# S5 branch of a hybrid streaming encoder: the skip term added by VectorE instead of through a table of diagonal blocks

## The chip, the cores and the metric

The kernel is one program on one core of a Trainium2 chip. The metric is the device time of an execution in microseconds; a kernel's time is the median of its runs. Shapes are written as partitions x elements.

## The reference, cut to what matters

One layer of an encoder runs over 256 prompt frames and 8 streams of 16 frames, 384 tokens of width 1024. A normalised input is projected to `u` (512 wide, the S5 branch), q, k, v, g and two gates. The S5 branch is a diagonal state-space model: 32 groups of 16 channels, each driving 64 complex states. Its output has a term that skips the states, `d_skip` times `u`, one factor for each channel:

```python
    y = (jnp.einsum('blgp,gjp->blgj', x_re, c_re.astype(f32))
         - jnp.einsum('blgp,gjp->blgj', x_im, c_im.astype(f32))
         + d_skip.astype(f32).reshape(S5_GROUPS, S5_GROUP) * uf)
    y = y.reshape(bsz, seq_len, S5_WIDTH)
    z = jax.nn.gelu(y)
    out = z * jax.nn.sigmoid(z @ w_glu.astype(f32) + b_glu.astype(f32))
```

A retention branch, a merge of both, and a mixture of 32 experts follow. All of it is computed by the kernel.

## The kernel before, in words

**Engines and order.** Each engine has its own instruction stream, written out by hand: `block.tensor` (PE), `scalar` (ACT), `vector` (DVE), `gpsimd` (POOL), `sync` (SP, which issues nearly all DMAs). Each stream runs in order; semaphores tie them. On ScalarE, VectorE and GpSimd the helper `run` makes each instruction signal and then waits for it, so that instructions of one engine don't overlap. The eight PSUM banks are handed out by `turn(name, bank)`: TensorE waits until the bank's last user has freed it (`frees=`), and without a bank given, the banks 0, 1, 2, 3, 7 are taken in rotation. `multiplied(eng, name)` waits until TensorE has filled a bank, `copied(eng, name)` until it is freed.

**The S5 stage** (about 40 to 155 us). Time is cut into chunks of `LC` = 4 frames, 96 chunks in all. State pairs are handled in 16 groups (`NST`), four for each a = 0..3, and each a also stands for 128 of the 512 channels.

- `u_chunks` (L609) multiplies u, with banks 0, 6, 4, 7 for c = 0..3. ScalarE's `u_out(c)` copies it in 16 pieces (L1147) into `U`, by chunk, and ends with a copy of one column into `stat` (L1148) that frees the bank.
- `b_transposes` (L460) brings the input matrices B into place over banks 1 to 3; ScalarE's `b_out` (L1172) copies them. Products g = 6 and 7 wait for copies g = 3 and 4, which ScalarE makes behind `u_out(0)`, `u_out(1)` and `decays(0)`.
- `within_chunks(a)` builds, in bank a, the table of how an input acts on an output within a chunk, 128x512: first the identity times the table `toep` (L573), then 64 small products (L579) on top. ScalarE's `toep_out(a)` (L1160) copies the bank over `toep`.
- `chunk_inputs(a)` (L563, banks 5 and 6) makes the inputs of the scan, VectorE's `states(a)` runs the scan over chunks (L1521 to L1541), and frees banks 5 and 6 with its first two instructions (L1521).
- `y_sum(a)` (L597, bank 4) adds both parts to y; `z_out(a)` on ScalarE (L1165, L1166) applies gelu from the bank into `zT` and frees it.

The skip term comes in through `toep`: GpSimd fills it with the identity's columns times `d_skip` (L1871), for which ScalarE has laid out `d_skip` by 16 small copies (L1103).

**Around it.** Eighteen products `split_gemm` (L510, j = 0..17, three for each of the panels ("in", 1) to ("in", 6)) run on TensorE in one list, with parts of the S5 stage between them: `chunk_inputs(1)`, `(2)`, `(3)` after j = 0, 1, 3 and `y_sum(0..3)` after j = 2, 4, 6, 9. Each weight panel is split into a high part, cast by ScalarE (`leading_parts`, L1137), and a low part, subtracted by VectorE (`lesser_parts`, L1501); both are needed before its first product. ScalarE copies each product out (L1190, L1192, L1196), and `leading_parts` of ("in", 2) stands right behind `toep_out(3)`. VectorE's order is states(0), lesser_parts(1), states(1), states(2), lesser_parts(2), states(3), lesser_parts(3), lesser_parts(4). SP loads a panel when the last product that read its place is done. GpSimd waits for y(3)'s bank and then loads masks and states of the retention branch (2 MB). Behind all that stand retention (200 to 265 us), gates and output projections (to 430 us) and the experts (to 680 us).

Of the kernel before, what the change touches and what calls it, by code (L numbers as in the profile page):

```python
# [14 lines left out]
T = 3  # L15
NTOK = T * 128
KD = D // 128
S5W = 512
NST = 16
# [19 lines left out]
LC = 4  # L39
# [59 lines left out]
def build(nc, A):  # L99
# [4 lines left out]
    with ctx:  # L104
# [16 lines left out]
        def at(off, *shape, dt=None):  # L121

            n = int(np.prod(shape))
            assert off + n <= WEIGHTS or WEIGHTS <= off and off + n <= WORDS, (off, shape)
            v = mem[0][:, off:off + n] if off < WEIGHTS else mem[1][:, off - WEIGHTS:off - WEIGHTS + n]
            if dt is not None:
                v = v.bitcast(dt)
            return shaped(v, *shape)
# [28 lines left out]
        vecs = keep(76)  # L157
        skips = keep(NST)
        DEAD = keep.next
# [48 lines left out]
        bprod = at(RING * PANEL, 4, NST, LC, 16)  # L208
        factor_tmp = at(W0 + 3072, 2, NST, 2)

        def bt(i, r):
# [106 lines left out]
        def down_loads(n):  # L318
# [16 lines left out]
                 "silu_c x_ssq x_ms x_rstd xn_ready scales1 scales3 prompt_xT prompt_x2T disc_exp expin_ready ang_ready disc_sin rotation_ready zeroed "  # L335
                 "skips_ready bb_ready ct_ready bst_ready bd_ready pq_ready diag_ready u_copied ada_read decay_ready rot_ready scanned h_ready z_ready oT_ready rope_done "
                 "qx_ready kd_ready kz_ready o_ssq o_ms o_rstd og_ready merged x2_ready "
# [44 lines left out]
        def multiplied(eng, name):  # L382

            b, n = turns[name]
            eng.wait_ge(full[b], n)
            return ps[b]
# [66 lines left out]
        def _(pe):  # L453
# [112 lines left out]
            def within_chunks(a):  # L566

                if a == 0:
                    pe.wait_ge(S["pq_ready"], 4)
                    pe.wait_ge(S["bd_ready"], 1)  # L570
                    pe.wait_ge(S["diag_ready"], 4)
                o = turn(("T", a), a)
                mm(o[:, :], ident, toep[:, 4 * a:4 * a + 4, :].rearrange("p q c -> p (q c)"), start=True, stop=False,  # L573
                   skip_group_check=True)
                for q in range(4):
                    i = 4 * a + q
                    for r in range(2):
                        for m in range(LC):
                            ins = mm(o[32 * m:32 * m + 32, 128 * q + 32 * m:128 * q + 128], bd[:, r, i, :],  # L579
                                     pq[:, r, i, 0:LC - m, :].rearrange("p l c -> p (l c)"), start=False,  # L580
                                     stop=q == 3 and r == 1, skip_group_check=True)
                filled(ins, ("T", a))
# [488 lines left out]
        def _(act):  # L1071
# [27 lines left out]
            for t in range(T):  # L1099
                run(A_(sqj, x_in[:, t, :], ACT.Square, accum_out=stat[:, t:t + 1]), "x_ssq")  # L1100
            for q in range(4):
                for m in range(LC):
                    run(cp(skips[32 * m:32 * m + 32, 4 * q:4 * q + 4], vecs[32 * q:32 * q + 32, V_D:V_D + 4]), "skips_ready")  # L1103
            act.wait_ge(S["x_rstd"], 1)
# [37 lines left out]
            def u_out(c):  # L1142

                o = multiplied(act, ("u", c))
                for q in range(4):
                    for m in range(LC):
                        run(cp(U[32 * m:32 * m + 32, 4 * c + q, :], o[32 * q:32 * q + 32, m:NTOK:LC]), "u_copied")  # L1147
                run(cp(stat[:, 60:61], o[:, 0:1]), frees=("u", c))  # L1148

# [8 lines left out]
            def toep_out(a):  # L1158
                o = multiplied(act, ("T", a))
                run(cp(toep[:, 4 * a:4 * a + 4, :].rearrange("p q c -> p (q c)"), o[:, :]), frees=("T", a))  # L1160

            def z_out(a):

                o = multiplied(act, ("y", a))
                run(A_(zT[:, a, :], o[:, 0:NTOK], ACT.Gelu_apprx_tanh), "z_ready")  # L1165
                run(cp(stat[:, 60:61], o[:, 0:1]), frees=("y", a))  # L1166

# [181 lines left out]
        def _(dve):  # L1349
# [161 lines left out]
            def states(a):  # L1511
# [29 lines left out]
                run(nc.vector.tensor_copy(hb[:, a % 2, :, :, NPC:NCH:FRAMES // LC], h0[:, :, 4 * a:4 * a + 4, :]), "h_ready")  # L1541

            states(0)
            lesser_parts(1)
            states(1)
            states(2)
            lesser_parts(2)
            states(3)
            lesser_parts(3)
            lesser_parts(4)  # L1550

            dve.wait_ge(S["tables_in"], 48)
# [264 lines left out]
        def _(pool):  # L1817
# [3 lines left out]
            def bc(v, axis, n):  # L1821
                v = v.unsqueeze(axis)
                shape = list(v.shape)
                shape[axis] = n
                return v.broadcast_to(shape)
# [40 lines left out]
            pool.wait_ge(S["ct_ready"], 2)  # L1866
            pool.wait_ge(S["skips_ready"], 16)
            for g in range(2):
                copied(pool, ("xT", "S", g))
            for q in range(4):  # L1870
                run(tt(toep[:, q::4, :], bc(ident, 1, 4), bc(skips[:, 4 * q:4 * q + 4], 2, 128), MUL), "diag_ready")  # L1871

# [220 lines left out]
```

## Time and profile before

| | us |
|---|---|
| median of 3 runs | 709.09 |
| lowest, highest | 706.4, 711.56 |
| the profiled execution | 711.34 |
| its span in the profile | 709.5 |
| TensorE busy | 633.7 (89%) |
| VectorE busy | 294.9 (42%) |
| ScalarE busy | 199.6 (28%) |
| GpSimd busy | 110.9 (16%) |
| granted TensorE clock, mean | 0.979 |

Engines: PE is TensorE's matmul, PEld its weight load, DVE is VectorE, ACT ScalarE, POOL GpSimd, SP SyncE; PEq, SPq and so on are their sequencers. L12 is line 12 of the kernel. An arrow "<-" before a name in brackets tells what ended an engine's idle time. The granted clock is the share of TensorE's full clock, 2.4 GHz; 0.5 is 1.2 GHz. Matmul records are pipelined, so their durations overlap.

### The profile page before, as it was taken

To read this page: it belongs to the slowest core of one execution; us is meant where nothing else is said; L and a number is where in the kernel's file an instruction comes from. 1 tells how busy PE (TensorE), PEld (TensorE's weight loads), DVE (VectorE), ACT (ScalarE), POOL (GpSimd) and SP (SyncE) were. 2 spreads that over 40 slices of the span, in tenths; PEclk is the share of its full clock that TensorE was granted. 3 is DMA by queue.
4 is the path that set the end of the run, shared out by engine and by line. 5 is a ranking of instruction groups with operands and counts; after the bars stand their busy time and mean duration, and the time that the engine had idled before them with its cause. 6 is when DMAs were issued, how large, how long until landed. Compare 5 with 4: busy or idle time off the path is not lost.

```text
span 709.5 us, 8932 instructions
## 1 busy us (share of the span) xinstructions
PE 633.7 (89%) x3538; PEld 387.2 (55%) x3538; DVE 294.9 (42%) x425; ACT 199.6 (28%) x388; POOL 110.9 (16%) x140
## 2 busy tenths in 40 slices
PE   1779999999999899999999997899999987787884
PEld 0246788876766667677886775443444432232331
DVE  5789796426325667236585536300000000000025
ACT  5469723333334131102003044122122211021111
POOL 6892000020001320001000001202121111121001
PEclk9999999999999999999999999899999999899998
DMA  9942120379755566673530388899999999999962
GB/s 366 427 152 58 78 85 37 119 270 377 256 210 225 188 232 239 251 295 121 236 119 0 120 341 340 327 419 416 419 421 417 420 420 421 423 422 419 353 239 89
DMA packets 30505, 191.00 MB, mean 269 GB/s; under 512 B 5883, under 2 KB 6399, under 8 KB 15232
## 3 DMA queue, kind: packets, MB, share of 16 engines
q1 hardware_dynamic: 20672, 167.50, 59.2%
q0 software_dynamic: 8208, 18.89, 7.4%
q10 hardware_dynamic: 1584, 4.04, 1.4%
q8 instruction: 29, 0.48, 0.3%
q14 instruction: 12, 0.10, 0.0%
HBM read 184.49 MB, written 16.40 MB: 283 GB/s over the span
## 4 chain that ended last, share of the span: by engine, by line
PE 69%; DMA 16%; DVE 5%; SPq 5%; ACT 3%; issue 2%; POOL 0%; DVEq 0%; POOLq 0%; ACTq 0%
PE bank L510 35%; PE bank L856 8%; DMA working<-in_p_up 6%; PE bank L886 5%; DMA working<-in_p_down 4%; DMA weights<-in_p_ada 4%; PE bank L489 2%; PE bank L460 2%; PE bank L609 2%; PE bank L918 2%; SPq L1018 1%; PE bank L519 1%; SPq L1016 1%; PE bank L833 1%; PE bank L597 1%
## 5 line engine op out<-in xcount | busy, mean ns | idle before, releaser
L510 PE MATMUL bank<-parts,parts 128*128 128x512 f32 x1080 | 259.4, 398 | 3.7 <-DVE working L1595 2.0
L510 PEld LDWEIGHTS bank<-parts,parts 128*128 128x128 f32 x1080 | 200.4, 188 | 62.9 <-issue 14.1
L1772 DVE TENSOR_TENSOR working<-working,bank 128x256 f32<-128x256 f32 x16 | 6.7, 422 | 198.0 <-ACT working L1289 198.0
L856 PE MATMUL bank<-weights,working 128*64 128x512 f32 x352 | 78.7, 594 | 11.2 <-DMA weights<-in_p_up 9.9
L856 PEld LDWEIGHTS bank<-weights,working 128*64 128x64 f32 x352 | 28.1, 137 | 59.7 <-issue 49.2
L1501 DVE TENSOR_TENSOR parts<-weights,parts 128x4096 fp32r<-128x4096 f32 (+1 forms) x10 | 40.0, 3999 | 40.2 <-ACT parts L1137 40.1
L886 PE MATMUL bank<-weights,working 128*64 128x512 f32 x176 | 40.4, 597 | 6.6 <-issue 4.2
L856 PE MATMUL bank<-working 128*64 128x512 f32 x160 | 38.5, 632 | 6.5 <-DMA working<-in_p_up 6.5
L1932 POOL DMA_INDIRECT working<-n_rows,working x16 | 16.2, 1013 | 145.1 <-PE bank L833 134.3
L1289 ACT ACTIVATE working<-bank 128x256 f32<-128x256 f32 x16 | 6.2, 385 | 111.5 <-PE bank L856 111.5
L1308 ACT ACTIVATE working<-bank,working 128x512 f32<-128x512 f32 x32 | 20.4, 684 | 58.3 <-PE bank L886 58.3
L1137 ACT CAST parts<-weights 128x4096 fp32r<-128x4096 f32 x9 | 32.6, 3623 | 5.2 <-DMA weights<-in_p_in 3.8
L471 PE MATMUL bank<-weights,working 128*32 128x512 f32 x64 | 12.5, 924 | 20.4 <-DMA weights<-in_p_ada 20.4
L856 PEld LDWEIGHTS bank<-working 128*64 128x64 f32 x160 | 13.6, 145 | 30.7 <-issue 24.3
L886 PEld LDWEIGHTS bank<-weights,working 128*64 128x64 f32 x176 | 13.7, 136 | 26.2 <-issue 22.2
L1487 DVE TENSOR_TENSOR parts<-weights,parts 128x4096 fp32r<-128x4096 f32 x6 | 26.5, 4425 | 0.2
L609 PE MATMUL bank<-working,weights 128*128 128x384 f32 x64 | 22.7, 517 | 3.9 <-ACT working L1123 3.9
L1217 ACT ACTIVATE working<-bank 128x512 f32<-128x512 f32 x12 | 7.2, 599 | 63.7 <-PE bank L510 63.7
L1282 ACT COPY working<-bank 128x512 f32<-128x512 f32 x32 | 17.2, 589 | 27.5 <-PE bank L833 27.5
L1486 DVE CAST parts<-weights 128x4096 fp32r<-128x4096 f32 x6 | 13.8, 2295 | 23.1 <-PE bank L510 16.6
L460 PEld LDWEIGHTS bank<-working 128*128 128x128 f32 (+2 forms) x160 | 17.7, 142 | 9.1 <-issue 6.6
L1938 POOL DMA_INDIRECT expert_rows<-working x15 | 15.0, 1001 | 43.9 <-ACT working L1308 40.5
(289 smaller groups left out, 727.9 us busy)
## 6 DMA issues: line engine op xcount, KB each, us to landing
weights<-in_p_up SPq DMA_DIRECT2D x21, 2048.0 KB, 24.8
weights<-in_p_in SPq DMA_DIRECT2D x11, 2048.0 KB, 9.4
weights<-in_p_down SPq DMA_DIRECT2D x10, 2048.0 KB, 24.5
working<-in_p_up SPq DMA_DIRECT2D x8, 2048.0 KB, 34.3
working<-in_p_ada SPq DMA_DIRECT2D x12, 1024.0 KB, 6.4
working<-in_p_down SPq DMA_DIRECT2D x10, 1024.0 KB, 29.1
weights<-in_p_ada SPq DMA_DIRECT2D x4, 2048.0 KB, 19.1
weights<-in_p_ada SPq DMA_DIRECT2D x4, 1024.0 KB, 6.4
```

The costliest lines, as they stand in the source:

```text
L460: ins = nc.tensor.transpose(o[0:n, off:off + m], piece, ident[0:m, 0:m])
L510: ins = mm(o[:, :], x[:, k, 128 * t:128 * t + 128], w[:, k, lo:lo + 512], start=k == 0 and n == 0, stop=k == kt - 1 and n == 2)
L609: ins = mm(o[n][:, 0:NTOK], wv[:, k, 128 * (c + n):128 * (c + n) + 128], nT[:, k, :], start=k == 0, stop=k == KD - 1)
L856: ins = mm(ps[2 + u][64 * e:64 * e + 64, :], xgT[:, u, k, 64 * e:64 * e + 64], ups[slot][:, e, 512 * k:512 * k + 512], start=k == 0, stop= ...
L886: ins = mm(ps[5 + hf][64 * e:64 * e + 64, :], hT[:, u, k, 64 * e:64 * e + 64], downs[slot][e][:, o_:o_ + 512], start=k == 0, stop=k == 1)
L1137: run(cp(panel_high(key, PANEL, 1), panel(key, PANEL, 1)), "w_high")
L1282: cp(at(B0 + u * 1024 + 512 * c, 512), ps[c][:, :]).then_inc(S["xgT_ready"], 1)
L1308: A_(to[:, 512 * hf:512 * hf + 512], ps[5 + hf][:, :], ACT.Copy, scale=gatecol[:, u, :])\
L1487: run(tt(low, v, high, SUB), ready)
L1501: run(tt(panel_low(key, PANEL, 1)[:, part], panel(key, PANEL, 1)[:, part], panel_high(key, PANEL, 1)[:, part], SUB), "w_split" if hi == PA ...
L1932: nc.gpsimd.indirect_dma_start(out=to, out_offset=None, in_=n2_d, in_offset=ind(ap=index, axis=0), bounds_check=NTOK - 1, oob_is_err=False ...
L1938: nc.gpsimd.indirect_dma_start(out=y_d, out_offset=ind(ap=index, axis=0), in_=of, in_offset=None, bounds_check=2 * NTOK - 1, oob_is_err=Fa ...
```

## The change

The identity product is gone from `within_chunks`; the first small product into each quarter of the bank now starts the sum. `toep` is no longer filled with diagonal blocks but cleared by GpSimd, and `toep_out` copies only the blocks on and above the diagonal, in four pieces of 32 partitions, with 4x128, 4x96, 4x64 and 4x32 elements. `u_out(c)` ends with a copy of the whole bank, 128x384, scaled by `d_skip`, into a new buffer `du[c]` in place of the copy of one column. VectorE adds `du[a]` to the bank of y(a) into `zT` and frees the bank (`skip_added(a)`, at four places of its list), and `z_out` applies gelu in place, waiting for VectorE. ScalarE's 16 small copies of `d_skip` are gone.

```diff
@@ -207,6 +207,8 @@
+        du = [at(2 * PANEL + 3072, NTOK), at(2 * PANEL + 3072 + NTOK, NTOK), modrow[:, 0, 0:NTOK], modrow[:, 2, 0:NTOK]]
@@ -568,16 +570,13 @@
                 if a == 0:
                     pe.wait_ge(S["pq_ready"], 4)
                     pe.wait_ge(S["bd_ready"], 1)
-                    pe.wait_ge(S["diag_ready"], 4)
                 o = turn(("T", a), a)
-                mm(o[:, :], ident, toep[:, 4 * a:4 * a + 4, :].rearrange("p q c -> p (q c)"), start=True, stop=False,
-                   skip_group_check=True)
                 for q in range(4):
                     i = 4 * a + q
                     for r in range(2):
                         for m in range(LC):
                             ins = mm(o[32 * m:32 * m + 32, 128 * q + 32 * m:128 * q + 128], bd[:, r, i, :],
-                                     pq[:, r, i, 0:LC - m, :].rearrange("p l c -> p (l c)"), start=False,
+                                     pq[:, r, i, 0:LC - m, :].rearrange("p l c -> p (l c)"), start=q == 0 and r == 0,
                                      stop=q == 3 and r == 1, skip_group_check=True)
                 filled(ins, ("T", a))
@@ -1098,9 +1097,6 @@
-            for q in range(4):
-                for m in range(LC):
-                    run(cp(skips[32 * m:32 * m + 32, 4 * q:4 * q + 4], vecs[32 * q:32 * q + 32, V_D:V_D + 4]), "skips_ready")
@@ -1145,7 +1141,7 @@
                 for q in range(4):
                     for m in range(LC):
                         run(cp(U[32 * m:32 * m + 32, 4 * c + q, :], o[32 * q:32 * q + 32, m:NTOK:LC]), "u_copied")
-                run(cp(stat[:, 60:61], o[:, 0:1]), frees=("u", c))
+                run(A_(du[c], o[:, 0:NTOK], ACT.Copy, scale=vecs[:, V_D + c:V_D + c + 1]), frees=("u", c))
@@ -1156,14 +1152,17 @@
             def toep_out(a):
-                o = multiplied(act, ("T", a))
-                run(cp(toep[:, 4 * a:4 * a + 4, :].rearrange("p q c -> p (q c)"), o[:, :]), frees=("T", a))
+                o = multiplied(act, ("T", a)).rearrange("p (q c) -> p q c", q=4)
+                act.wait_ge(S["toep_zeroed"], 1)
+                for m in range(LC):
+                    rows = slice(32 * m, 32 * m + 32)
+                    run(cp(toep[rows, 4 * a:4 * a + 4, 32 * m:128], o[rows, :, 32 * m:128]),
+                        frees=("T", a) if m == LC - 1 else None)
 
             def z_out(a):
 
-                o = multiplied(act, ("y", a))
-                run(A_(zT[:, a, :], o[:, 0:NTOK], ACT.Gelu_apprx_tanh), "z_ready")
-                run(cp(stat[:, 60:61], o[:, 0:1]), frees=("y", a))
+                copied(act, ("y", a))
+                run(A_(zT[:, a, :], zT[:, a, :], ACT.Gelu_apprx_tanh), "z_ready")
@@ -1540,14 +1539,23 @@
+            def skip_added(a):
+
+                o = multiplied(dve, ("y", a))
+                run(tt(zT[:, a, :], du[a], o[:, 0:NTOK], ADD), frees=("y", a))
+
             states(0)
             lesser_parts(1)
             states(1)
+            skip_added(0)
             states(2)
             lesser_parts(2)
+            skip_added(1)
             states(3)
             lesser_parts(3)
+            skip_added(2)
             lesser_parts(4)
+            skip_added(3)
@@ -1864,11 +1872,9 @@
             pool.wait_ge(S["ct_ready"], 2)
-            pool.wait_ge(S["skips_ready"], 16)
             for g in range(2):
                 copied(pool, ("xT", "S", g))
-            for q in range(4):
-                run(tt(toep[:, q::4, :], bc(ident, 1, 4), bc(skips[:, 4 * q:4 * q + 4], 2, 128), MUL), "diag_ready")
+            run(nc.gpsimd.memset(toep, 0.0), "toep_zeroed")
```

## Rows read from the trace of the kernel before

**Rows 1.** The page, busy time by engine: us, share of the span, instructions.

```profile
PE 633.7 (89%) x3538; PEld 387.2 (55%) x3538; DVE 294.9 (42%) x425; ACT 199.6 (28%) x388; POOL 110.9 (16%) x140
```

**Rows 2.** The chain that ended last, 52 to 104 us: start, length, what.

```profile
66.11 1.27 PE bank L460 x8
67.38 0.86 PE bank L573 x2
...
77.74 1.05 PE bank L573 x2
...
80.66 5.77 PE bank L510 x24
...
93.78 1.76 PE bank L563 x16
95.53 5.60 PE bank L510 x24
101.14 2.12 PE bank L597 x96
```

**Rows 3.** ScalarE in order of time: start, length, line, operation, idle time before.

```profile
55.07 4.16 ACT L1147 COPY working<-bank 32x96 f32<-32x96 f32 x16
...
77.33 1.82 ACT L1160 COPY working<-bank 128x512 f32<-128x512 f32 x3
80.80 0.59 ACT L1160 COPY working<-bank 128x512 f32<-128x512 f32 x1 [1.65 <-PE bank L579]
...
110.62 3.62 ACT L1137 CAST parts<-weights 128x4096 fp32r<-128x4096 f32 x1 [0.90 <-DMA weights<-in_p_in]
```

**Rows 4.** ScalarE by line and shape: busy us, mean ns of one, idle time before.

```profile
L1147 ACT COPY working<-bank 32x96 f32<-32x96 f32 x64 | 14.7, 230 | 2.0
...
L1207 ACT COPY working<-bank 128x384 f32<-128x384 f32 x8 | 3.8, 480 | 1.9 <-PE bank L460 1.7
...
L1160 ACT COPY working<-bank 128x512 f32<-128x512 f32 x4 | 2.3, 587 | 1.7 <-PE bank L579 1.6
...
L1165 ACT ACTIVATE weights<-bank 128x384 f32<-128x384 f32 x4 | 2.0, 492 | 1.6 <-PE bank L597 1.6
...
L1148 ACT COPY working<-bank 128x1 f32<-128x1 f32 x4 | 0.6, 159 | 0.1
...
L1308 ACT ACTIVATE working<-bank,working 128x512 f32<-128x512 f32 x32 | 20.4, 684 | 58.3 <-PE bank L886 58.3
...
L1282 ACT COPY working<-bank 128x512 f32<-128x512 f32 x32 | 17.2, 589 | 27.5 <-PE bank L833 27.5
```

**Rows 5.** Busy time by stretch: length, PE, PEld, DVE, ACT, POOL, PEclk, DMA, GB/s.

```profile
36.50:40.40 3.90, 0.01 (x1) 0.00 (x0) 2.75 (x4) 2.49 (x8) 3.66 (x4) 1.00 0.91 387
40.40:45.00 4.60, 4.57 (x9) 2.61 (x10) 4.50 (x4) 4.43 (x6) 4.38 (x4) 0.63 0.03 9
443.60:452.00 8.40, 7.58 (x19) 4.15 (x19) 5.39 (x19) 0.00 (x0) 2.42 (x3) 0.59 0.89 347
```

**Rows 6.** TensorE in order of time, 24 to 66 us.

```profile
30.61 3.31 PE L471 MATMUL bank<-weights,working 128*32 128x512 f32 x16 [2.65 <-DMA weights<-in_p_ada]
...
40.43 12.25 PE L609 MATMUL bank<-working,weights 128*128 128x384 f32 x32 [3.93 <-ACT working L1123]
...
53.83 10.49 PE L609 MATMUL bank<-working,weights 128*128 128x384 f32 x32
```

**Rows 7.** VectorE in order of time, around lesser_parts(1) and states(1).

```profile
85.15 4.43 DVE L1501 TENSOR_TENSOR parts<-weights,parts 128x4096 fp32r<-128x4096 f32 x1 [4.20 <-ACT parts L1137]
89.61 1.94 DVE L1521 TENSOR_TENSOR working<-working,bank 128x768 f32<-128x768 f32 x2
91.59 0.56 DVE L1522 TENSOR_TENSOR working<-working 128x384 f32<-128x384 f32 x1
```

**Rows 8.** GpSimd in order of time, the filling of toep.

```profile
47.56 8.90 POOL L1871 TENSOR_TENSOR working<-working 128x512 f32<-128x512 f32 x4
```

**Rows 9.** The panel ("in", 6): its issue, cast, lesser part, product, and DMA then.

```profile
163.63 0.33 SPq L965 DMA_DIRECT2D weights<-in_p_in x1
...
174.31 3.62 ACT L1137 CAST parts<-weights 128x4096 fp32r<-128x4096 f32 x1 [1.30 <-issue]
...
178.04 4.43 DVE L1501 TENSOR_TENSOR parts<-weights,parts 128x4096 fp32r<-128x4096 f32 x1 [7.01 <-ACT parts L1137]
...
186.11 5.82 PE L510 MATMUL bank<-parts,parts 128*128 128x512 f32 x24
...
170.00:175.00 5.00, 5.00 (x26) 3.20 (x25) 0.99 (x2) 2.57 (x3) 0.00 (x0) 1.00 0.97 397
```

More of the change, by code:

```diff
@@ L157, in build @@
         vecs = keep(76)
-        skips = keep(NST)
+        keep.next += NST
         DEAD = keep.next
@@ L335, in build @@
                  "silu_c x_ssq x_ms x_rstd xn_ready scales1 scales3 prompt_xT prompt_x2T disc_exp expin_ready ang_ready disc_sin rotation_ready zeroed "
-                 "skips_ready bb_ready ct_ready bst_ready bd_ready pq_ready diag_ready u_copied ada_read decay_ready rot_ready scanned h_ready z_ready oT_ready rope_done "
+                 "toep_zeroed bb_ready ct_ready bst_ready bd_ready pq_ready u_copied ada_read decay_ready rot_ready scanned h_ready z_ready oT_ready rope_done "
                  "qx_ready kd_ready kz_ready o_ssq o_ms o_rstd og_ready merged x2_ready "
```

## The prediction

> **What bounds the kernel now.** I read the engines' busy time first: TensorE works 89% of the span, the others 42% or less [rows 1]. So a change that takes work from TensorE can pay and one that gives work to ScalarE (28%) looks free. The average hides that, in the stage that is edited, ScalarE is full. Next comes the chain of waits over this stage [rows 2]. The reader is to see that from 53.2 to 66.1 us the chain runs over ScalarE (its copies of u, L1147), and from 66.1 us over TensorE without a gap: transposes, then four rounds of identity product (L573) and 64 small products (L579), then `split_gemm` j = 0 (L510) at 80.66, j = 1, the scan inputs `chunk_inputs(2)` (L563) at 93.78 and j = 2 at 95.53. Third, ScalarE in order of time [rows 3]: behind `u_out(3)` come three `toep_out` back to back from 77.33; only the fourth waits (1.65 us) for its product. So ScalarE is here just 2 us ahead of TensorE.
>
> Who waits for these copies is in the code. `turn` without a bank takes 0, 1, 2, 3, 7 in rotation, and the only such turn before j = 0 is that of ("ada", 0). So j = 0 takes bank 1, which holds `("T", 1)`: it can't start before `toep_out(1)` is done. In the trace that is at 77.33 + 2 x 0.61 = 78.55, and TensorE comes at 80.66: 2.1 us of slack.
>
> **The change part by part.**
>
> *TensorE.* Four identity products go, two records each. The first takes 0.86 and the last 1.05 of the chain [rows 2], the two between them 0.89 and 1.06 there: 3.86 us. Nothing is added; the flag `start` on other products costs nothing, for the instruction stays the same.
>
> *ScalarE, du.* Each of four `u_out` ends with a scaled copy of 128x384 from a bank in place of a copy of 128x1. The latter takes 159 ns; a 128x384 activation with constant scale takes 492 ns, and a scale read from memory adds 684 - 589 = 95 ns at 128x512 [rows 4]. So 587 ns, 0.43 more each. Bounds: 0.32 (480 ns as a plain copy) and 0.44 (598).
>
> *ScalarE, toep_out.* One copy of 128x512 (587 ns) becomes four of 32 partitions, with 512, 384, 256 and 128 elements. Partitions don't matter much (32x96 takes 230 ns, which is 480 for 128x384 less 288 elements at 0.87 ns, about what 480 to 587 for 128 more elements gives). I take 587 + 480 + 373 + 258 = 1.70 us, the third by one more step of 107, the fourth from 32x96 plus 32 elements at 0.87 ns. Each is followed by a wait for itself, seen as 0.02 to 0.03 us between copies: 1.79 us in place of 0.61. Bounds: 1.7 without gaps, and 2.4 if every piece cost a whole copy. The Trainium skill, "ScalarE: Activation LUTs", section What ACT_TABLE_LOAD costs, says that back-to-back activations overlap by about 93 ns, with 186 ns fixed and 0.833 ns an element; by it, an estimate, the four would take 1.44 us and the sum below would be 0.7 lower. The trace doesn't agree here: the sixteen copies of L1147, 230 ns each, take 4.16 us [rows 3], 260 ns apart, so nothing overlaps and the row decides.
>
> *When TensorE is ready for j = 0.* BT transposes at 66.11 wait for a ScalarE copy that now stands behind two du: + 0.86. Then - 3.86 in all: 80.66 + 0.86 - 3.86 = 77.66.
>
> *When bank 1 is free.* toep_out(0) starts at 77.33 + 4 x 0.43 = 79.05; two of 1.79 end at 82.63; with 0.05 for the semaphore j = 0 starts at 82.68. That is 2.0 later than 80.66: the 3.86 us are lost, and TensorE stands idle for 5.0 us.
>
> *TensorE's clock after that gap.* [rows 5] show it: TensorE does nothing from 36.5 to 40.4 and the granted clock then is 0.63 on average over 40.4 to 45 (its levels are 2.4 GHz, 1, and 1.2 GHz, 0.5). What that costs shows in two halves of one job [rows 6]: the first 32 products of L609 take 12.25 us, the same 32 later 10.49. So 1.8 us; counted by the clock, (1 - 0.63) x 4.6 = 1.7. From 443.6 to 452 the mean is 0.59, which is (1 - 0.59) x 8.4 = 3.4 us lost. Between a gap of 5.0 us with dense work behind it and these two, the first is nearer; I charge 1.7 us, with bounds 0 and 3.4. A page's rule beside it: the Trainium skill, "TensorE: Matmul & The Clock Gate", section The HAM clock gate, says that the throttled level is the default and that activity releases it. By this rule the sum has the 1.7, and without it would be 1.7 lower; the trace agrees by its two stretches below full clock, 0.63 and 0.59.
>
> *The second path from toep_out.* All four end at 79.05 + 7.16 = 86.21. `leading_parts(("in", 2))` (3.62) ends at 89.85, `lesser_parts(1)` on VectorE (4.43) at 94.3, before 89.6 [rows 7]. Behind it stand the products of `states(1)` that free the banks of `chunk_inputs(2)`: free at 95.3 and 96.3, which before were 91.6 at the latest. TensorE alone would come there at 93.78 + 2.0 + 1.7 = 97.5. So this path is hidden by 1.2 us; were the clock not lost it would be hidden by nothing: TensorE at 95.8 waits until 96.3 for the second half only, in about the time the first takes. If the pieces cost 2.4 us each it ends 2.4 us later and adds about 1.
>
> *VectorE.* Four additions of 128x384 with one bank operand. VectorE's 128x384 takes 0.56 [rows 7]: 2.3 us in all. What they wait for matters more. skip_added(0) stands ahead of states(2) and waits for y(0), at about 103.26 + 3.7 = 107.0; states(2) then starts at 107.6 and frees the banks of chunk_inputs(3) at 109.6. TensorE wants them one `split_gemm` (5.8) after y(0), at 112.8: 3.2 us of slack. states(2) ends at 117, the cast of ("in", 3) [rows 3] at 114.24 + 3.7 = 117.9, so its lesser part isn't held up. skip(2) and skip(3) come behind lesser_parts(3) and (4), which makes ScalarE wait 5 us behind its cast for z_out, with product copies j = 7 and j = 10 behind it; five banks rotate, so TensorE doesn't see it.
>
> *GpSimd.* Four products of 128x512 (8.90 us [rows 8]) become one clearing of the same 2048 words, with no operand to read: at most as long. Whatever VectorE gains from a GpSimd that is done sooner it gains before 63 us, and then it waits for u(3), filled at 64.3 [rows 6], and for the scan inputs at 71: hidden. GpSimd's loads of masks and states wait for y(3)'s bank, which VectorE now frees behind lesser_parts(4), at about 163.4, 8 us later than before. Those 2 MB then run beside the 2 MB panel ("in", 6), issued at 163.6 + 3.7. Its lesser part ended at 182.5 and is wanted at 186.4 [rows 9]: 3.9 us of cover. At the 397 GB/s of that stretch 3.5 MB take 8.8 us, less than the 10.7 us from the panel's issue to its cast before. No cost.
>
> *ScalarE before 25 us.* 16 copies of 32x4 go, but TensorE there waits for the ada panels, the last time at 30.61 [rows 6], and the activations that they delay are done before. Nothing.
>
> **The sum.** - 3.86 + 0.86 + 5.0 (wait for bank 1) + 1.7 (clock) = + 3.7 us. Later stages are released by TensorE's own products, so the shift passes to the end. The profiled execution took 711.3 (span 709.5 and 1.8 around it) and would take 715.0; it stands 2.2 above the median, 709.1, by which I forecast **712.8**.
>
> **Rivals.**
> A. The clock stays up, or falls and recovers inside the gap: + 2.0, so 711.1. For it: TensorE's start in the gap's shadow isn't fixed by any row. Against: both stretches behind idle time cost. Chance 0.25.
> B. A longer time at the lower clock, or dear pieces: + 5.4, so 714.5. For it: the 3.4 us from 443.6 on. Against: dense work follows here. Chance 0.15.
> C. The gain arrives (the other side): ScalarE isn't waited for, and j = 0 starts at 77.66: - 3.0, so 706.1. It decides if bank 1 is free by then, or if j = 0 takes a bank that is. Even with no added cost ScalarE frees bank 1 at 78.55, giving - 2.1. Chance 0.05.
> D. The waits move into the queues: VectorE waiting for y(0) or the panel ("in", 6) arriving late, each after more than its cover of 3.2 and 3.9 us; then every microsecond beyond goes on top. To pass 1% it needs 3.4 beyond the forecast, in all + 7.1 or more: 716.5 or so. Against: the covers above. Chance 0.10.
> My forecast (+ 3, + 4.5) has 0.45.
>
> **The numbers.** About 1% (7.1 us) is what a measurement of this kernel can tell from no change. The runs before spread from 706.4 to 711.6, so a median can be off by 1.5. The range reaches from just under A less that spread to D: 707.5 to 718. Faster by over 1% needs more than C: 0.03. Slower: D and an unlucky part of B, 0.13. Within: 0.84.
>
> **What would show it.** In the changed profile: du about 0.59 us, the four pieces of toep_out together about 1.8; TensorE idle about 5 us before the first L510, released by toep_out(1), that line at about 82.7; a granted clock of 0.5 for some 3 us behind it; chunk_inputs(2) ending at about 99; all later rows of TensorE about 3.7 later. I am wrong if TensorE has no gap before j = 0, if the clock doesn't fall, or if TensorE waits again between 100 and 190 us.

## The result, and the profile after

| | before | after |
|---|---|---|
| median, us | 709.15 (5 runs, 706.4 to 711.56) | 714.44 (5 runs, 713.47 to 715.53) |
| ratio | | 1.0076, 95% interval 1.0046 to 1.0106 |
| the profiled execution | 711.34 | 714.67 |
| its span | 709.5 | 712.8 |
| TensorE busy | 633.7 | 627.8 |

The change makes the kernel 5.3 us slower (3.3 to 7.5 by the interval), within 1%. The forecast was 712.8, 3.7 us more. A second series of the same two kernels gave 1.0108 (1.0076 to 1.0140), medians 717.75 and 708.94. So the sign is clear, and the size lies between 3.3 and 9.9 us by the two intervals.

TensorE of the kernel after in order of time (start, length, line, operation, idle time before it and what ended it), from the second half of the u products to `y_sum(0)`:

```profile
49.74 10.49 PE L608 MATMUL bank<-working,weights 128*128 128x384 f32 x32
60.06 1.47 PE L462 MATMUL bank<-working,weights 128*128 128x128 f32 x12
62.99 1.28 PE L462 MATMUL bank<-working,weights 128*128 128x128 f32 x8 [1.46 <-ACT working L1171]
...
68.03 5.43 PE L578 MATMUL bank<-working,weights 128*32 128x128 f32 x192
78.72 8.37 PE L512 MATMUL bank<-parts,parts 128*128 128x512 f32 x24 [5.26 <-issue]
...
94.28 1.92 PE L565 MATMUL bank<-working 128*128 128x96 f32 x16
95.98 5.82 PE L512 MATMUL bank<-parts,parts 128*128 128x512 f32 x24
101.73 2.19 PE L596 MATMUL bank<-working 128*32 128x96 f32 x96
```

The reader is to see the T products in one block of 192 with no identity product between them, then the gap of 5.26 us ahead of the first `split_gemm`, and that this product takes 8.37 us where its like take 5.8. The wait has no releaser by name ("issue"); the code gives it: the copy of T(1). ScalarE in that stretch, in order of time:

```profile
74.45 0.58 ACT L1144 ACTIVATE working<-bank,working 128x384 f32<-128x384 f32 x1
75.06 7.14 ACT L1159 COPY working<-bank 32x512 f32<-32x512 f32 x16
82.24 3.61 ACT L1133 CAST parts<-weights 128x4096 fp32r<-128x4096 f32 x1
```

And by line and shape (busy us, mean ns of one, idle time before):

```profile
L1159 ACT COPY working<-bank 32x512 f32<-32x512 f32 x4 | 2.3, 576 | 0.1
L1159 ACT COPY working<-bank 32x384 f32<-32x384 f32 x4 | 1.9, 470 | 0.1
L1159 ACT COPY working<-bank 32x256 f32<-32x256 f32 x4 | 1.5, 363 | 0.1
...
L1144 ACT ACTIVATE working<-bank,working 128x384 f32<-128x384 f32 x2 | 1.2, 581 | 0.1
L1159 ACT COPY working<-bank 32x128 f32<-32x128 f32 x4 | 1.0, 258 | 0.1
```

The sixteen pieces of `toep_out` run without a pause, 7.14 us, 1.785 for each four. Eight of them, T(0) and T(1), end at 75.06 + 3.57 = 78.63, and TensorE starts at 78.72. Before, the four copies took 1.82 for three and waited for the last product [rows 3]. The granted clock (the figure ahead of the DMA share) over the end of the gap and the product behind it; in the kernel before it is 1.00 in both stretches:

```profile
77.00:83.00 6.00, 4.28 (x10) 3.44 (x11) 0.32 (x2) 5.62 (x13) 0.00 (x0) 0.54 0.01 3
83.00:88.00 5.00, 5.00 (x25) 4.16 (x25) 2.04 (x1) 3.65 (x3) 0.00 (x0) 0.87 0.00 0
```

Further on there is one more wait that the kernel before doesn't have. `ada_half` multiplies by one of eight 1 MB pieces (in_p_ada) that SP loads in turn with the panels. TensorE's fourth, in order of time:

```profile
179.20 1.06 PE L491 MATMUL bank<-working 128*32 128x512 f32 x8 [1.41 <-DMA working<-in_p_ada]
```

What it hangs on, from the chain that ended last (start, length):

```profile
165.32 13.84 DMA working<-in_p_ada
```

SP's issues of the panel ("in", 6) and of this transfer:

```profile
164.29 0.33 SPq L964 DMA_DIRECT2D weights<-in_p_in  x1
165.32 0.33 SPq L936 DMA_DIRECT2D working<-in_p_ada  x1
```

GpSimd's loads of masks, with the states behind them:

```profile
160.61 1.11 POOL L1885 DMA_DIRECT2D working<-in_c_mask  x2 [107.79 <-DVE weights L1545]
```

The 1 MB piece issued at 165.32 took 13.84 us to land. GpSimd's 2 MB were issued from 160.61 on, 4.7 us ahead of it, and in the kernel before from 155.60 on, 9.1 us ahead. There the like product had no wait; its issue, its product, and the DMA view's row for that one transfer, which ends with the us from issue to landing:

```profile
164.66 0.33 SPq L937 DMA_DIRECT2D working<-in_p_ada  x1
177.07 1.06 PE L489 MATMUL bank<-working 128*32 128x512 f32 x8
working<-in_p_ada SPq DMA_DIRECT2D x1, 1024.0 KB, 12.1
```

So in the kernel before the piece landed at about 176.8, just 0.3 us before TensorE came for it. The transfer became 1.7 us longer, and there was no slack to take it.

**The first 50 us differ too, but not by the change.** In the two first traces TensorE reaches the second half of the u products (L609, after: L608) at 53.83 before and 49.74 after, 4.1 us earlier, so that the spans differ by 3.3 us only. The code up to there is nearly the same. Where the kernels were traced again, the start of each half is:

| trace | first half, start and length | second half | second half to `y_sum(0)` | `y_sum(0)` to the end |
|---|---|---|---|---|
| before | 40.43, 12.25 | 53.83 | 47.24 | 608.4 |
| before, again | 39.10, 12.25 | 52.50 | 47.23 | 608.8 |
| after | 38.03, 10.56 | 49.74 | 51.99 | 611.1 |
| after, again | 38.00, 12.25 | 51.40 | 50.81 | 609.9 |

The early part varies by several microseconds with one and the same code, in part by the clock granted there. That most of the 4.1 us is such variation shows across the kernels below: seven traces with the changed early part start the second half between 49.67 and 53.84, and four with the early part of before between 51.41 and 53.83. The means are 51.5 and 52.6, and the values under 51.4 are all of changed kernels, so that a gain of about a microsecond there isn't excluded. The stage from the second half on repeats to 0.01 us in the kernel before. So this distance is what I compare in all that follows. By it the change costs 4.75 and 3.58 us, and the 1.4 and 1.0 us wait comes on top: 6.2 and 4.6. From the second half to the end it is 7.4 and 4.7 us: the first pair has 1.2 us more behind the wait. From the first product of the panel ("in", 6) to the end, where none of the kernels below was edited, eleven traces have 522.0 to 524.7 us, so 1.2 us there can't be laid to the change.

### The profile page after: what moved, and what is told of

It is laid out like the page before. It is cut to its first block, busy times and chain, and to the rows that moved or that the text cites. A ratio compares the mean times of both kernels' runs of the same rounds, so it can differ in the third digit from the quotient of the medians.

```text
span 712.8 us, 8912 instructions
## 1 busy us (share of the span) xinstructions
PE 627.8 (88%) x3530; PEld 387.2 (54%) x3530; DVE 295.1 (41%) x429; ACT 202.0 (28%) x380; POOL 107.5 (15%) x137
## 4 chain that ended last, share of the span: by engine, by line
PE 68%; DMA 18%; DVE 5%; SPq 3%; issue 3%; ACT 2%; POOL 1%; DVEq 0%; POOLq 0%; ACTq 0%
PE bank L512 34%; PE bank L855 8%; DMA working<-in_p_up 6%; PE bank L885 5%; DMA working<-in_p_down 4%; DMA weights<-in_p_ada 4%; PE bank L491 2%; DMA working<-in_p_ada 2%; PE bank L462 2%; SPq L1015 2%; PE bank L917 2%; PE bank L608 1%; PE bank L521 1%; PE bank L832 1%; PE bank L596 1%
## 5 line engine op out<-in xcount | busy, mean ns | idle before, releaser
L855 PE MATMUL bank<-weights,working 128*64 128x512 f32 x352 | 80.4, 605 | 10.2 <-DMA weights<-in_p_up 8.9
L885 PE MATMUL bank<-weights,working 128*64 128x512 f32 x176 | 40.3, 597 | 6.8 <-issue 4.9
L473 PE MATMUL bank<-weights,working 128*32 128x512 f32 x64 | 9.4, 713 | 22.1 <-DMA weights<-in_p_ada 22.1
L608 PE MATMUL bank<-working,weights 128*128 128x384 f32 x64 | 21.0, 487 | 3.1 <-DVE working L1451 3.1
L1485 DVE CAST parts<-weights 128x4096 fp32r<-128x4096 f32 x6 | 13.8, 2294 | 23.3 <-PE bank L512 16.6
```

Source lines behind the costliest of these rows:

```text
L608: ins = mm(o[n][:, 0:NTOK], wv[:, k, 128 * (c + n):128 * (c + n) + 128], nT[:, k, :], start=k == 0, stop=k == KD - 1)
L855: ins = mm(ps[2 + u][64 * e:64 * e + 64, :], xgT[:, u, k, 64 * e:64 * e + 64], ups[slot][:, e, 512 * k:512 * k + 512], start=k == 0, stop= ...
L885: ins = mm(ps[5 + hf][64 * e:64 * e + 64, :], hT[:, u, k, 64 * e:64 * e + 64], downs[slot][e][:, o_:o_ + 512], start=k == 0, stop=k == 1)
```

## The experiments

Theory 1 was that ScalarE's added work holds bank 1 and then, through its cast, VectorE's list, and that TensorE's clock falls in the gap. The rivals were that TensorE's work counts as such, that VectorE's additions and waits carry the loss, and that the early difference belongs to the change.

### The two kernels again

No edit; 

> The changed kernel, unchanged, beside the others of its group. Theory 1 (ScalarE frees bank 1 late, and TensorE's clock falls behind the gap): TensorE idle 5.3 us before the first split_gemm, that product 8.4 us instead of 5.8, y_sum(0) at the same distance from the second half of the u products as in its first trace (101.80 - 49.74 = 52.1 us). Theory 2 (the 2 us by which TensorE was ahead before that stage is luck of the clock): the two halves of the u products vary between traces, 12.25 or 10.5 us for the first, with the code the same. Ratio to the kernel before 1.005 to 1.011.

> The kernel before, traced once more. Theory 2: the first half of the u products takes 10.5 or 12.25 us by the clock granted there; where it takes 10.5, the span is 2 to 4 us below 709.5, and the difference of the two kernels' spans is 7.4 us, not 3.3. Rival: the early 4 us are an effect of the change (fewer copies on ScalarE, a shorter GpSimd list), then the first half takes 12.2 us again here.

The first half of the u products in the kernel before, from TensorE in order of time:

```profile
39.10 12.25 PE L609 MATMUL bank<-working,weights 128*128 128x384 f32 x32 [2.92 <-DVE working L1452]
```

The same in the changed kernel, with its first `split_gemm` and the late `ada_half`:

```profile
38.00 12.25 PE L608 MATMUL bank<-working,weights 128*128 128x384 f32 x32 [3.07 <-DVE working L1451]
...
80.39 7.18 PE L512 MATMUL bank<-parts,parts 128*128 128x512 f32 x24 [5.28 <-issue]
...
179.28 1.07 PE L491 MATMUL bank<-working 128*32 128x512 f32 x8 [1.00 <-DMA working<-in_p_ada]
```

Changed kernel: 717.75 us, ratio 1.0108 (1.0076 to 1.0140). The gap is there again, 5.28 us. The product behind it takes 7.18 us in place of 8.37, where the kernel before has 5.84, so the clock's part of the loss is 1.3 us here and 2.5 in the first trace. The distance was 50.81, not the 52.1 that I expected, by about that. This trace is of the fastest execution of the six (713.87), so it doesn't show what the others, with a median of 717.75, have more; their mean granted clocks, 0.974 to 0.976, are below its 0.980.

The first half took 12.25 us in the changed kernel too, so its 10.56 doesn't come with the change each time. But the kernel before showed 12.25 again, as the rival said, and with a span of 708.5 all the same; 10.5 was seen in three traces, all of kernels with the changed early part. Within the changed kernel the early part is shown to vary by 1.7 us. The two further kernels that differ from it only behind 60 us, `bank4` and `skips_first` below, start the second half at 49.67 and 52.54.

### Identity products put back

```diff
@@ within_chunks
+                    pe.wait_ge(S["toep_zeroed"], 1)
...
+                mm(o[:, :], ident, toep[:, 4 * a:4 * a + 4, :].rearrange("p q c -> p (q c)"), start=True, stop=False,
+                   skip_group_check=True)
-                                     ..., start=q == 0 and r == 0,
+                                     ..., start=False,
```

> The changed kernel with the four identity products put back, over the cleared table: they add zero, so the result is the same and TensorE has the 3.86 us of work again. Theory 1: that work lies within the time that TensorE waits for ScalarE; idle before the first split_gemm falls from 5.3 to about 1.4 us, the clock stays at 1.00, so the product takes 5.8 instead of 8.4 us: 2 to 2.6 us faster than the changed kernel, about 1.004 against the kernel before. Rival (TensorE's work counts): 3.9 us slower than the changed kernel, ratio 1.013.

TensorE of this kernel, in order of time:

```profile
53.81 10.49 PE L611 MATMUL bank<-working,weights 128*128 128x384 f32 x32
...
82.73 5.81 PE L512 MATMUL bank<-parts,parts 128*128 128x512 f32 x24 [1.13 <-issue]
...
103.18 2.20 PE L599 MATMUL bank<-working 128*32 128x96 f32 x96
```

The granted clock over the same stretches as above:

```profile
77.00:83.00 6.00, 4.87 (x129) 3.67 (x119) 4.37 (x9) 5.53 (x16) 0.00 (x0) 1.00 0.01 3
83.00:88.00 5.00, 5.00 (x23) 4.02 (x22) 0.00 (x0) 4.75 (x9) 0.00 (x0) 1.00 0.01 3
```

715.31 us, ratio 1.0063 (1.0037 to 1.0088), against 1.0076 and 1.0108 of the changed kernel: not slower with four more products; the intervals overlap, so the times alone don't show it faster. The gap shrinks from 5.3 to 1.13 us, the first product takes 5.81 us, and the distance is 49.37: 2.6 and 1.4 us less than the changed kernel's, and 2.13 more than before. So the removed 3.86 us of TensorE's work bring nothing, for they lie in the wait, and the clock's fall adds nearly all of the 1.4 to 2.6. (The fourth `ada_half` waits 1.0 us here too.) What is left is 2.1 us. That this is ScalarE's lateness is the reading so far, and the next kernel tests it.

### Only ScalarE's additions, in the kernel before

The new buffers `du` are as in the change and left out here.

```diff
-                run(cp(stat[:, 60:61], o[:, 0:1]), frees=("u", c))
+                run(A_(du[c], o[:, 0:NTOK], ACT.Copy, scale=vecs[:, V_D + c:V_D + c + 1]), frees=("u", c))
-                o = multiplied(act, ("T", a))
-                run(cp(toep[:, 4 * a:4 * a + 4, :].rearrange("p q c -> p (q c)"), o[:, :]), frees=("T", a))
+                o = multiplied(act, ("T", a)).rearrange("p (q c) -> p q c", q=4)
+                for m in range(LC):
+                    rows = slice(32 * m, 32 * m + 32)
+                    run(cp(toep[rows, 4 * a:4 * a + 4, 32 * m:128], o[rows, :, 32 * m:128]),
+                        frees=("T", a) if m == LC - 1 else None)
```

> The kernel before with only ScalarE's additions: the scaled copies du (which nothing reads) and toep_out in four pieces. Nothing on VectorE or GpSimd changes. Theory 1 (ScalarE's added time is what costs): second half of the u products to y_sum(0) 47.2 + 2.1 = 49.3 us as with the identity products put back, idle 1.1 us before the first split_gemm, no wait at 179 us; 2.1 us slower than the kernel before, ratio 1.003. Rival (VectorE's additions and waits carry the loss): as fast as the kernel before.

Both ends of the distance, and two rows of what TensorE waited for between 55 and 300 us (us in total, times, longest); three more, at the retention stage, are in the other kernels too:

```profile
52.49 10.49 PE L610 MATMUL bank<-working,weights 128*128 128x384 f32 x32
...
101.72 2.19 PE L598 MATMUL bank<-working 128*32 128x96 f32 x96
...
PE bank L461 <- ACT working L1176: 1.3, 1, 1.3
PE bank L511 <- issue: 1.1, 1, 1.1
```

711.23 us, ratio 1.0029 (1.0008 to 1.0049). The distance is 101.72 - 52.49 = 49.23 us, 2.0 more than before, and the waits are about those of the last experiment; the late `ada_half` has none. VectorE's four additions aren't in this kernel, nor is GpSimd's part of the change, so ScalarE's added work is shown to be the cause of these 2 us.

### The first product in another bank

The argument `bank=None` that `split_gemm` gets for it, and hands to `turn`, is left out here and in the kernels below.

```diff
-                split_gemm((*key, j % 3), key, j % 3, high1, nTlow, KD, ready="n1_split")
+                split_gemm((*key, j % 3), key, j % 3, high1, nTlow, KD, ready="n1_split", bank=4 if j == 0 else None)
+                if j == 0:
+                    rotating[0] += 1
```

> The changed kernel with the first split_gemm in bank 4, which u_out(2) has freed 3 us before, instead of bank 1; the rotation for all others is kept. Theory 1: TensorE has no wait before it (starts at the end of the T products, about 5.3 us earlier), but then waits at chunk_inputs(2) for VectorE's states(1), which stands behind ScalarE's cast and lesser_parts(1): scan inputs at about 91.4 and 92.4 us by the times of the first trace, so chunk_inputs(2) ends at 93.3 in place of 96.2: 2.9 us faster than the changed kernel, less if the clock falls in the new gap (5 us). Ratio 1.002 to 1.006. Rival (the bank isn't what it waits for): no change at all, idle stays 5.3 us.

TensorE in order of time:

```profile
73.28 5.84 PE L512 MATMUL bank<-parts,parts 128*128 128x512 f32 x24
...
91.39 3.70 PE L565 MATMUL bank<-working 128*128 128x96 f32 x16 [4.91 <-DVE working L1522]
```

VectorE in order of time:

```profile
85.83 4.42 DVE L1502 TENSOR_TENSOR parts<-weights,parts 128x4096 fp32r<-128x4096 f32 x1 [8.54 <-ACT parts L1135]
90.29 1.94 DVE L1522 TENSOR_TENSOR working<-working,bank 128x768 f32<-128x768 f32 x2
```

Busy time and granted clock in the gap and behind it:

```profile
86.40:91.30 4.90, 0.08 (x1) 0.00 (x0) 4.83 (x3) 2.06 (x5) 0.00 (x0) 0.95 0.00 0
91.30:95.00 3.70, 3.61 (x17) 3.65 (x18) 3.53 (x6) 0.00 (x0) 0.00 (x0) 0.50 0.00 0
```

714.84 us, ratio 1.0072 (1.0044 to 1.0099). The wait for the bank is gone, TensorE starts with the end of the T products: that the gap is bank 1 is shown. And 4.91 us of wait appear at `chunk_inputs(2)`, for the products of `states(1)`, which stand on VectorE behind the lesser part of ("in", 2) and that behind ScalarE's cast. I had expected 2.9 us of gain, less if the clock fell; the distance is 101.86 - 49.67 = 52.19, none. The place was right and the price not: the clock fell behind this gap too, `chunk_inputs(2)` took 3.70 us in place of 1.92 and the next product 7.13.

### Both paths taken away

```diff
@@ TensorE, j = 0..17
+                if j == 1:
+                    rotating[0] = 4
+                split_gemm(..., bank=4 if j == 0 else None)
@@ ScalarE
+            leading_parts(("in", 2))
             for a in range(4):
                 toep_out(a)
-            leading_parts(("in", 2))
```

> The changed kernel with the first split_gemm in bank 4, the next ones in 7, 0, 1, 2, 3, and ScalarE's leading_parts of (in, 2) ahead of the four toep_out. Theory 1 (two paths, both through ScalarE, hold TensorE up): with both taken away the identity products' 3.86 us are a gain at last: second half of the u products to y_sum(0) 47.2 + 1.0 - 3.9 = 44.4 us against 52.0 and 50.8 of the changed kernel and 47.2 of the kernel before; no idle time over 0.5 us at L512 and L565. With the 1.0 us wait at 179 us that is 1.9 us faster than the kernel before, ratio 0.997. Rival (VectorE's added work or the waits for y hold it): 47 us or more and a new wait after chunk_inputs(3).

TensorE in order of time:

```profile
73.27 5.84 PE L512 MATMUL bank<-parts,parts 128*128 128x512 f32 x24
78.95 1.92 PE L565 MATMUL bank<-working 128*128 128x96 f32 x16
80.65 5.81 PE L512 MATMUL bank<-parts,parts 128*128 128x512 f32 x24
86.30 1.92 PE L565 MATMUL bank<-working 128*128 128x96 f32 x16
88.00 5.82 PE L512 MATMUL bank<-parts,parts 128*128 128x512 f32 x24
93.75 2.19 PE L596 MATMUL bank<-working 128*32 128x96 f32 x96
```

706.94 us, ratio 0.9971 (0.9948 to 0.9993). No gap is left from 64 us to the fourth `ada_half`, here at 171 us (1.1 us), the distance is 93.75 - 49.67 = 44.08 us (44.4 expected), 7.9 and 6.7 less than the changed kernel's. The distance ends before VectorE's first addition, so it says nothing of them. They lie between `y_sum(0)` and the first product of the panel ("in", 6). That stretch is 85.04 and 85.05 us in the two traces of the kernel before; it is 85.05 in the next kernel and in the best one, which have all four additions, and 86.1 to 86.5 where the fourth `ada_half` waits. So they cost nothing but by that wait.

### VectorE's additions ahead of the lesser parts

```diff
+            skip_added(2)
             lesser_parts(3)
-            skip_added(2)
+            skip_added(3)
             lesser_parts(4)
-            skip_added(3)
```

> The changed kernel with skip_added(2) and (3) ahead of lesser_parts(3) and (4) on VectorE, where that engine waits for ScalarE's casts anyway. Theory 1: GpSimd's masks and states are then issued at about 153 instead of 160.6 us, the 1.0 to 1.4 us wait of TensorE for an ada panel at about 179 us (ada_half, L491) is gone, and so is ScalarE's wait of 5 us for z_out; 1.0 to 1.4 us faster than the changed kernel, ratio about 1.006. The stage before (second half of the u products to y_sum(0), 51 to 52 us) doesn't change. Rival (the wait at 179 us comes from something else, the panel's own place): it stays.

GpSimd's loads, in order of time:

```profile
154.38 1.11 POOL L1885 DMA_DIRECT2D working<-in_c_mask  x2 [102.69 <-DVE weights L1545]
```

TensorE's fourth `ada_half`, for which the transfer took 11.1 us:

```profile
179.38 1.06 PE L491 MATMUL bank<-working 128*32 128x512 f32 x8
```

715.22 us, ratio 1.0094 (1.0064 to 1.0125). The loads start 6 to 7 us earlier, 12.6 ahead of the piece, and the wait at 179 us is gone; that it came from the moved loads is shown by the traces. In the times it doesn't show: the ratio of about 1.006 that I expected was missed, and a gain of 1.0 to 1.4 us lies within the intervals of both (1.0076 and 1.0108 for the changed kernel).

### All of it together, and the same order without the change

```diff
@@ ScalarE, beside the edits of the last two kernels
             u_out(1)
-            decays(0)
             b_out(3, 8)
+            decays(0)
```

> As bank_lead, and decays(0) behind b_out(3..7) on ScalarE, and skip_added(2), (3) ahead of lesser_parts(3), (4) on VectorE. Theory 1: another 1.4 us before the B transposes and 1.0 to 1.4 at 179 us; second half of the u products to y_sum(0) 42.9 us; 4.3 us faster than the kernel before, ratio 0.994.

TensorE in order of time; there is no wait in it from 55 us to the retention stage:

```profile
64.16 2.61 PE L462 MATMUL bank<-working,weights 128*128 128x128 f32 x20
...
75.88 5.84 PE L512 MATMUL bank<-parts,parts 128*128 128x512 f32 x24
...
96.36 2.19 PE L596 MATMUL bank<-working 128*32 128x96 f32 x96
```

704.47 us, ratio 0.9939 (0.9918 to 0.9959): faster than both kernels. The distance is 96.36 - 53.84 = 42.52 us (42.9 expected), 4.7 less than before. The kernel before got the same order (bank, cast first, decays later) and kept its identity products, diagonal table and copies:

> The kernel before with the same reordering as the best version (first split_gemm in bank 4, then 7, 0, 1, 2, 3; leading_parts of (in, 2) ahead of the toep_out; decays(0) behind b_out), but with the identity products, the diagonal table and ScalarE's old copies. Theory 1 (the reordering alone isn't worth much, it lets the change pay): second half of the u products to y_sum(0) 47.2 less the 0.5 us wait before the B transposes = 46.7 us, ratio 0.999; so the best version is 4.2 us faster by that stage through the change itself. Rival (the reordering is the gain and the change adds nothing): 43 us and ratio 0.994.

```profile
51.41 10.49 PE L609 MATMUL bank<-working,weights 128*128 128x384 f32 x32
...
77.54 5.84 PE L510 MATMUL bank<-parts,parts 128*128 128x512 f32 x24
...
98.02 2.19 PE L597 MATMUL bank<-working 128*32 128x96 f32 x96
```

710.47 us, ratio 1.0011 (0.9989 to 1.0032), distance 46.61. The order alone takes 0.6 us from the stage, as expected (46.7), and nothing that the times can tell. Under the same order the change takes 46.61 - 42.52 = 4.1 us from the stage, about the 3.86 us of the identity products on the chain. By the ratios of the two series, 0.9939 and 1.0011, it is 0.7%, about 5 us, and their intervals don't meet.

## Why the prediction was right, point by point

The main mechanism came as forecast: ScalarE frees bank 1 late, TensorE stands idle and its clock falls. Counted from the second half of the u products, where the early difference is out of it, `split_gemm` j = 0 was to start 28.85 us later (82.68 - 53.83) and started 28.98 later. Two things were luck. The profiled execution took 714.67 where 715.0 was forecast, but it did so by a start 4.1 us early, against 1.05 us more in the stage, the 1.4 us wait that I hadn't seen and 1.2 us at the end. And the range, 707.5 to 718, holds the time before too, so that lying in it says little. One of my own signs of being wrong did come: TensorE waits again between 100 and 190 us, at 179.

- **Where the removed work went.** Right. The chain from the last B transposes to the end of the T products is 62.99 to 73.45 = 10.5 us against 66.11 to 80.66 = 14.5 before [rows 2], and all of the 4.0 us turned into waiting. That it is worth nothing as long as ScalarE is late is shown by putting it back.
- **Sizes on ScalarE.** Right: du 0.58 (0.587 forecast), four pieces 1.785 (1.79). The row of L1147 was the better guide than a price with overlap, for here each copy waits for the one before it. The estimate of 1.44 us, by the figures of the Trainium skill, "ScalarE: Activation LUTs", section What ACT_TABLE_LOAD costs, counts an overlap of back-to-back activations; this kernel has none to show, and its four pieces took 1.785. The B transposes waited 1.46 us in place of 0.48, 0.98 more (0.86).
- **The wait for bank 1.** Right: 5.26 and 5.28 us (5.0). Moving the product to bank 4 took it away.
- **The clock.** Right in kind, and it varies: 8.37 - 5.84 = 2.5 us and 7.18 - 5.84 = 1.3 us in the two traces, 7.23 - 5.84 = 1.4 in `skips_first`, 1.7 forecast. With the gap cut to 1.13 us it didn't fall.
- **The second path, hidden by 1.2 us.** Right, by 1.9 us: states(1) freed its banks at 92.4 and TensorE came to chunk_inputs(2) at 94.3. I had priced it only for a clock that stays up, as a short wait. With the first wait taken away too, TensorE comes 5.4 us early and it is a gap of 4.9 us with a fall of the clock of its own.
- **VectorE's additions.** Right: 0.55 us each, skip_added(0) waited 4.2 us for y(0), ScalarE 2.2 us for it and TensorE for neither; ScalarE waited 5.2 us for z twice, and no wait of TensorE's follows from it.
- **GpSimd's later loads: no cost.** Wrong, the one step that failed. I laid the 2 MB against the panel ("in", 6) and found 3.9 us of cover (3.6 by the row of the product that [rows 9] show, 186.11). That held: its lesser part ended at 184.4, wanted at 188.25. The loads were moved by 5.0 us, to 160.6, not by 8 to 163.4. But behind the panel in SP's queue stands the 1 MB piece that TensorE wants at 177.8, and no row of its slack was read; it was 0.3 us. It landed 1.4 and 1.0 us late. With it the sum would have been + 4.7 to + 5.1, and measured were 5.3 and, in the second series, 7.7 by its ratio.
- **The sum.** The stage cost 4.75 and 3.58 us where 3.7 was forecast, the missed wait 1.4 and 1.0: 6.2 and 4.6 by the traces. The second series is 1.5 to 3.1 us above that; its trace, of its fastest execution, shows no other wait up to 300 us that the kernel before doesn't have, and what makes up the rest stays open.

## What to carry to other kernels

Work taken from the busiest engine is only worth its time if that engine doesn't then wait for the one that has to serve it; before moving work to an engine with a low average, find what it does in that very stage and which buffer's release stands behind it. When a handover gets later, look at each transfer queued behind the one that it delays, not only at the largest. And a gain that doesn't come may be a reordering away: here another bank, a cast placed first, `decays(0)` placed later and two additions placed earlier turned + 0.8% into - 0.6%.

## What the runs showed of the hardware

In this stage a gap on TensorE cost more than itself. With 5.3 us of idle time the granted clock fell (0.54 on average over 77 to 83 us in the first trace) and the next 24 products lost 2.5 and 1.3 us; with 4.9 us it was 0.50 behind the gap, and 1.8 us were lost on 16 small products and 1.3 on the next; with 1.13 us, none. The loss isn't fixed: one and the same gap of 5.3 us cost 1.3 to 2.5. And the clock's falls in the first 50 us, where TensorE waits for panels, differ from one execution to the next: with the same code up to there the second half of the u products started anywhere from 49.7 to 53.8 us. A distance between two landmarks of this stage, past that part, repeated to 0.01 us in the kernel before. A 1 MB transfer took 13.8 and 13.4 us to land where GpSimd's 2 MB were issued 4.7 and 4.5 us ahead of it, 12.1 where they were 9.1 ahead, and 11.1 where they were 12.6 ahead.
